# Angles on GpSimd, later modulation pieces, and one reciprocal for a pair of softmax heads, in a two-block transformer kernel

## The edit

The masked scores are reduced with a factor of minus the head's scale and a minimum, so that the result is the exponential's bias at once, and the exponential takes a scale of -1. The reciprocal (and the gate factor) is taken for a pair of heads in one instruction, and both heads' weights are announced together. The angle operations move from VectorE to GpSimd, spelled with multiply and subtract; the sine moves from unit 2 to unit 5, and VectorE waits for it just ahead of the rotation. Layer 0 takes two steps beside each unit, its modulation pieces 5 to 8 are asked for later, and piece 9 with its four steps moves into the up-projections of queries, keys and values.

```diff
-        IN_STEPS = [[2, 2, 2, 4, 4] + [2] * 5, [0, 4, 4, 4] + [2] * 6]
-        IN_OUT = [{2: 4, 3: 5, 5: 6, 6: 7, 8: 8, 10: 9}, {2: 4, 3: 5, 4: 6, 6: 7, 8: 8, 10: 9}]
+        IN_STEPS = [[2] * 10, [0, 4, 4, 4] + [2] * 6]
+        IN_OUT = [{2: 4, 4: 5, 6: 6, 8: 7, 10: 8}, {2: 4, 3: 5, 4: 6, 6: 7, 8: 8, 10: 9}]
...
             for u in range(2):
                 plain(*[cols_piece(w_uq[l], k0, k0 + 2, (UQ_W * u, UQ_W * u + UQ_W)) for k0 in range(0, QR // P, 2)])
+                for _ in range(0 if l else 2):
+                    ada_piece()
...
-        LATE_AT = 2
+        LATE_AT, SINES_AT = 2, 5
...
+            def angles_of_positions():
+
+                pool.wait_ge(pos_ready, 1)
+                for t in range(T):
+                    pool.tensor_scalar(trig[:, 2, 32 * t:32 * t + 24], cst[:, C_INV:C_INV + 24], posc[:, t:t + 1], None, ALU.mult)
+                    link(pool.tensor_scalar(trig[:, 2, 32 * t + 24:32 * t + 32], cst[:, C_INV + 24:C_INV + 32],
+                                            posc[:, 2 + t:3 + t], None, ALU.mult))
+                turnsn, part_of = tiny[:, 16:80], stat[:, 24:88]
+                for a, ahead in ((1, 0.0), (0, 0.25)):
+                    link(pool.tensor_scalar(turnsn, trig[:, 2, :], 1 / TWO_PI, ahead, ALU.mult, ALU.add))
+                    link(pool.tensor_scalar(turnsn, turnsn, ROUNDER, None, ALU.add))
+                    link(pool.tensor_scalar(turnsn, turnsn, -ROUNDER, None, ALU.add))
+                    src = trig[:, 2, :]
+                    for part in (PI_A, PI_B, PI_C):
+                        link(pool.tensor_scalar(part_of, turnsn, part, None, ALU.mult))
+                        link(pool.tensor_tensor(trig[:, a, :], src, part_of, ALU.subtract))
+                        src = trig[:, a, :]
...
+                pool.sem_inc(angles, 1)
...
                 rstd_parts(IN_TURN)
+                if l == 0:
+                    angles_of_positions()
                 rstd(12, QR)
...
                     linear((for_dve, for_dve), lambda c, t: lat(6 + c)[:, t * P:(t + 1) * P])
+                if l == 0:
+                    modulation(9)
...
-                                ins = act.activation(sm[:, n, cols], sm[:, n, cols], ACT.Exp, scale=jobs[i]["scale"],
+                                ins = act.activation(sm[:, n, cols], sm[:, n, cols], ACT.Exp, scale=-1.0,
                                                      bias=mx[:, n, t:t + 1], accum_out=rs[:, n, t:t + 1])
...
             def late_parameters():
-                columns_out((2, 3, 4, 5), (104, 104, 120, 120))
-
                 seen.more(angles)
...
                     if l == 0 and u == LATE_AT:
+                        columns_out((2, 3, 4, 5), (104, 104, 120, 120))
+                    if l == 0 and u == SINES_AT:
                         late_parameters()
...
-                                                               scale=1.0, scalar=-3e38, op0=ALU.add, op1=ALU.max,
+                                                               scale=-j["scale"], scalar=3e38, op0=ALU.add, op1=ALU.min,
                                                                accum_out=mx[:, n, t:t + 1])
                             link(ins)
                             dve.sem_inc(for_dve.read, 1)
-                            dve.tensor_scalar(mx[:, n, :], mx[:, n, :], -j["scale"], None, ALU.mult).then_inc(s_masked, 1)
+                            dve.sem_inc(s_masked, 1)
...
-                            link(dve.reciprocal(rs[:, n, :], rs[:, n, :]))
-                            gate = j["heads"][e]["gate"]
-                            if gate is not None:
-                                g = gn[:, 1, :].rearrange("p (t n) -> p t n", t=T)[:, :, gate]
-                                link(dve.tensor_tensor(rs[:, n, :], rs[:, n, :], g, ALU.mult))
-                            dve.sem_inc(weights_ready, 1)
+                        gate0, gate1 = [hd["gate"] for hd in j["heads"]]
+                        if gate0 is None:
+                            dve.reciprocal(pair, pair).then_inc(weights_ready, 2)
+                        else:
+                            link(dve.reciprocal(pair, pair))
+                            g = gn[:, 1, :].rearrange("p (t n) -> p n t", t=T)[:, gate0:gate1 + 1:gate1 - gate0, :]
+                            dve.tensor_tensor(pair, pair, g, ALU.mult).then_inc(weights_ready, 2)
...
             def late_parameters():
...
-                for t in range(T):
-                    dve.tensor_scalar(trig[:, 2, 32 * t:32 * t + 24], cst[:, C_INV:C_INV + 24], posc[:, t:t + 1], None, ALU.mult)
...
-                dve.sem_inc(angles, 1)
+                dve.sem_inc(pos_ready, 1)
                 seen.more(c_exp, 1)
-                seen.more(sines)
...
+                if l == 0:
+                    seen.more(sines)
                 kpe = proj[:, :, QR + KVR:SB0].rearrange("p t (h e) -> p t h e", h=1)
...
                 features_out(pcol[:, l, 16:24])
+                for _ in range(0 if l else 2):
+                    ada_step()
                 split_unit()
...
                     read(for_dve, dve.tensor_copy(qmla[:, 1, u * UQ_W:(u + 1) * UQ_W], b[:, 0:UQ_W]))
+                    for _ in range(2 if u == 0 and l == 0 else 0):
+                        ada_step()
...
+                if l == 0:
+                    modulation_out(l, 9)
```

More of the change, by code:

```diff
@@ L158, in two_blocks @@
         tiny = sb("tiny", [P, 80])
-        stat = sb("stat", [P, 24])
+        stat = sb("stat", [P, 88])
         mx = sb("mx", [P, NSM, T])
@@ L263, in two_blocks @@
         pos_cast = sem("pos_cast")
+        pos_ready = sem("pos_ready")
         angles = sem("angles")
@@ L658, in diagonal @@
                                    fill=0.0, base=0, channel_multiplier=-1).then_inc(told, 1)
+            def angles_of_positions():
[14 more added lines that the diff above has]
+                        src = trig[:, a, :]
+                    if ahead:
+                        link(pool.tensor_scalar(trig[:, a, :], trig[:, a, :], TWO_PI * ahead, None, ALU.add))
+                    link(pool.tensor_scalar(trig[:, a, :], trig[:, a, :], PI_SAFE, -PI_SAFE, ALU.min, ALU.max))
+                pool.sem_inc(angles, 1)
             pool.memset(qz[:, :, :], 0.0).then_inc(zeroed, 1)
@@ L1941, in softmax_heads @@
                             dve.sem_inc(for_dve.read, 1)
-                            dve.tensor_scalar(mx[:, n, :], mx[:, n, :], -j["scale"], None, ALU.mult).then_inc(s_masked, 1)
+                            dve.sem_inc(s_masked, 1)
                     if 1 <= i < len(jobs) + 1:
                         j = jobs[i - 1]
-                        for e in range(2):
-                            n = (2 * (i - 1) + e) % NSM
+                        n0 = 2 * (i - 1) % NSM
+                        pair = rs[:, n0:n0 + 2, :]
+                        for n in (n0, n0 + 1):
                             seen.more(s_exp)
@@ L1953, in softmax_heads @@
                                                                    accum_out=rs[:, n, t:t + 1])
-                                link(ins)
-                            link(dve.reciprocal(rs[:, n, :], rs[:, n, :]))
-                            gate = j["heads"][e]["gate"]
-                            if gate is not None:
-                                g = gn[:, 1, :].rearrange("p (t n) -> p t n", t=T)[:, :, gate]
-                                link(dve.tensor_tensor(rs[:, n, :], rs[:, n, :], g, ALU.mult))
-                            dve.sem_inc(weights_ready, 1)
+                        if j["weight"]:
+                            link(ins)
+                        gate0, gate1 = [hd["gate"] for hd in j["heads"]]
[5 more added lines that the diff above has]
+                            dve.tensor_tensor(pair, pair, g, ALU.mult).then_inc(weights_ready, 2)
                     if fill is not None and i - 1 in fill:
```

## The computation

```python
def rope_tables(positions, rot_dim, dtype):
    inv = ROPE_THETA ** (-jnp.arange(0, rot_dim, 2, dtype=jnp.float32) / rot_dim)
    ang = positions.astype(jnp.float32)[..., None] * inv
    return jnp.cos(ang)[:, None].astype(dtype), jnp.sin(ang)[:, None].astype(dtype)

# first block, each of 2 layers
mod = c_act @ w_ada[l] + b_ada[l]                  # 1024 -> 6 * 1024
shift1, scale1, gate1, shift2, scale2, gate2 = jnp.split(mod, 6, axis=-1)
hdn = modulate(rmsnorm(x, norm1_g[l]), shift1, scale1)
proj = hdn @ w_in[l]                               # latents, heads, gates
q = to_heads(rmsnorm(q_lat, q_norm_g[l]) @ w_uq[l], N_HEADS_MLA)
kv = to_heads(rmsnorm(c_kv, kv_norm_g[l]) @ w_ukv[l], N_HEADS_MLA)
# rope on q_pe, k_pe; softmax(q k^T * scale) v under a causal mask: 8 latent heads and
# 8 MoBA heads (one block of keys here), and 8 stick-breaking heads between them;
# then the gated sum of three output products, w_out, and a squared-ReLU feed-forward

# second block, each of 2 layers: softmax heads again (forgetting, gated sparse, dilated)
def masked_softmax(scores, mask):
    s = jnp.where(mask, scores, NEG_INF_2)
    m = jnp.max(s, axis=-1, keepdims=True)
    e = jnp.where(mask, jnp.exp(s - m), 0.0)
    den = jnp.maximum(jnp.sum(e, axis=-1, keepdims=True), 1e-30)
    return e / den, m + jnp.log(den)
o = gb[..., 0:1] * o_c + gb[..., 1:2] * o_s + gb[..., 2:3] * o_w
```

## Where the time went without the edit

| | |
|---|---|
| median of 3 runs | 1762.75 us (1761.47 to 1767.28) |
| profiled execution | 1765.69 us, span 1764.0 us |
| TensorE matmul busy | 1697.8 us (96%) |
| VectorE busy | 1180.5 us (67%) |
| ScalarE busy | 836.3 us (47%) |
| GpSimd busy | 125.9 us (7%) |
| TensorE clock granted, whole run | 0.988 |
| DMA | 323.71 MB, mean 184 GB/s |

### One profiled run, no edit

The page is one execution under the profiler, slowest core; times in us unless marked ns, Lnnn a source line. Parts: engine busy times, 40 slices in busy tenths (PEclk is TensorE's granted clock), DMA queues, the critical chain, the costliest instruction groups (busy, mean ns, idle before and its releaser), DMA issues. The chain is left out here.

```text
span 1764.0 us, 24759 instructions
## 1 busy us (share of the span) xinstructions
PE 1697.8 (96%) x9275; PEld 1381.1 (78%) x9275; DVE 1180.5 (67%) x2156; ACT 836.3 (47%) x1473; POOL 125.9 (7%) x271
## 2 busy tenths in 40 slices
PE   6899999999999999999999999999999999999998
PEld 3787676589887796774799878766998787669986
DVE  6787555866866875657745675655788766657885
ACT  3335364355443352652455353464554544645552
POOL 1000011000000000210000010141000100410000
PEclk8999999999999999999999999899999999999999
DMA  9787424557854975326465646604665466036652
GB/s 340 273 292 240 144 82 142 181 190 265 298 177 153 351 265 173 120 96 215 144 217 189 193 143 225 169 1 141 206 183 187 158 215 179 1 121 215 187 184 84
DMA packets 185913, 323.71 MB, mean 184 GB/s; under 512 B 13541, under 2 KB 101185, under 8 KB 185793
## 3 DMA queue, kind: packets, MB, share of 16 engines
q1 hardware_dynamic: 183200, 320.54, 55.8%
q10 hardware_dynamic: 2592, 1.57, 0.3%
HBM read 321.02 MB, written 1.05 MB: 183 GB/s over the span
## 5 line engine op out<-in xcount | busy, mean ns | idle before, releaser
L1747 DVE TENSOR_TENSOR ring_r<-ring,high 128x1024 fp32r<-128x1024 f32 (+3 forms) x382 | 450.6, 1195 | 274.3 <-ACT high L1323 265.8
L1323 ACT ACTIVATE high<-ring 128x1024 fp32r<-128x1024 f32 (+3 forms) x382 | 393.0, 1037 | 483.1 <-PE bank L701 345.7
L701 PE MATMUL bank<-ring_r,featT_r 128*128 128x512 f32 (+3 forms) x864 | 330.5, 383 | 0.0
L701 PE MATMUL bank<-high,featT_r 128*128 128x512 f32 (+3 forms) x680 | 265.8, 391 | 7.2 <-DVE ring_r L1747 4.6
L701 PE MATMUL bank<-featT_r,high 128*128 128x256 f32 x960 | 272.6, 284 | 0.0
L701 PE MATMUL bank<-featT_r,ring_r 128*128 128x256 f32 x960 | 271.6, 283 | 0.0
L701 PE MATMUL bank<-oT_r,high 128*128 128x256 f32 x960 | 271.6, 283 | 0.0
L701 PE MATMUL bank<-high,oT_r 128*128 128x512 f32 (+3 forms) x680 | 258.2, 380 | 0.0
L701 PE MATMUL bank<-high,gates_r 128*128 128x512 f32 x736 | 230.0, 390 | 3.4 <-DVE ring_r L1747 2.6
L701 PEld LDWEIGHTS bank<-featT_r,high 128*128 128x128 f32 x960 | 184.2, 192 | 1.0 <-DVE ring_r L1747 0.7
L701 PEld LDWEIGHTS bank<-oT_r,high 128*128 128x128 f32 x960 | 184.2, 192 | 0.3 <-issue 0.2
(11 more groups left out here) (259 smaller groups left out, 2232.9 us busy)
## 6 DMA issues: line engine op xcount, KB each, us to landing
ring<-in_w_ff SPq DMA_DIRECT2D x128, 512.0 KB, 4.8
ring<-in_w_ada SPq DMA_DIRECT2D x96, 512.0 KB, 5.7
ring<-in_w_up SPq DMA_DIRECT2D x176, 256.0 KB, 3.3
ring<-in_w_in SPq DMA_DIRECT2D x64, 464.0 KB, 5.7
ring<-in_w_in SPq DMA_DIRECT2D x48, 512.0 KB, 5.5
ring<-in_w_in SPq DMA_DIRECT2D x48, 474.0 KB, 4.9
ring<-in_w_down SPq DMA_DIRECT2D x44, 512.0 KB, 3.4
ring<-in_w_out SPq DMA_DIRECT2D x24, 512.0 KB, 5.2
```

The costliest lines, as they stand in the source:

```text
L701: ins = pe.matmul(o, a, b, start=start, stop=stop, skip_group_check=True)
L1323: act.activation(it["high"], it["raw"], ACT.Copy).then_inc(high_ready, 1)
L1747: dve.tensor_tensor(it["low"], it["raw"], it["high"].bitcast(F32), ALU.subtract).then_inc(low_ready, 1)
```

## On the chip

New time over old: 0.9971, so close to no change.

The changed kernel takes 1758.97 us (median of 9 runs, 1757.23 to 1760.85) against 1764.72 us for the kernel before (median of 9 runs, the three of the page before among them, 1761.47 to 1767.28): 5.75 us less, a ratio of 0.9971 with a 95% interval of 0.9962 to 0.9981. The forecast was 9.0 us less.

A forecast was written before the change was run, and what follows sets the result against it. TensorE was taken to bound the kernel; 7.3 us for the wait and slow clock plus 2.6 us for softmax made 9.9 us, less 0.9 us for DMA: 1762.75 - 9.0 = 1753.7 us, between 1748.5 and 1759 us.

The forecast's parts named there:

- main term: First input projection, at modulation piece 5: TensorE's 4.9 us wait and 2.4 us of slow clock go, 7.3 us.
- the softmax term: Softmax stages: scaling of the maximum and a reciprocal per pair saved, 1.3 us for each of two layers, 2.6 us.
- the four moved accumulation steps of modulation piece 9: Query up-projection: the four steps moved there land where VectorE idles, counted as 0.
- The 0.9 us that the prediction gave back to DMA behind the gap: Behind the closed gap: DMA moves 321 GB/s at a share of 0.92, so 0.9 us of gain was subtracted.
- the way to the other side: TensorE waits for DMA instead and softmax pairs start GpSimd later; gain and loss cancel at about 1763 us; same 0.11.

## Review

### Why the prediction was right in its main term and wrong in its size

**The main cause of the 5.75 us is that TensorE no longer waits for modulation piece 5.** Before, it stood 4.92 us in the first input projection until VectorE had summed that piece, and the clock granted over the 7 us behind was 0.66 on the mean. After the change no wait stands ahead of the matmuls of piece 5, TensorE is busy for 7.00 of 7.00 us from 88 us on at a clock of 1.00, and the up-projections begin 8.30 us earlier, 7.5 us when the 0.81 us of matmuls that moved behind them are taken off. Of these, 4.92 us are the wait; the other 2.6 us are put down to the clock, as TensorE's other waits up to there stayed the same within 0.1 us. The prediction had added a wait of 4.9 us and 2.4 us for the slow clock to 7.3 us, and this step was right. The clock was at the lower of its two levels (1.2 and 2.4 GHz) when TensorE started again: the two matmuls behind the gap took 2.04 us, and after the change 1.02 us; 0.66 is a mean over both levels. The Trainium skill, "TensorE: Matmul & The Clock Gate", section "What's actually happening", has the throttled state as the default and activity as what releases it. The trace agrees: 0.66 behind 4.92 us of idle time, 1.00 without it.

**Which part closes the gap: either one.** The prediction named the move of the angles and the later request together. With the angles put back on VectorE the kernel took 1759.62 us and no wait for the accumulator was left; with the modulation pieces put back and the angles on GpSimd it took 1758.29 us and the accumulator was done 0.75 us ahead of its use. The piece was late by 4.92 us, and both the angles (4.4 us of VectorE, then 1.41 us of waiting for ScalarE) and asking one weight unit later (at 93.19 us, against 83.67 us with the pieces put back) cover that. With only the softmax heads put back as they were, the kernel took 1758.76 us, as fast as with the whole change, so the gain comes from these moves and not from the softmax. Doing both added nothing that could be measured.

**The step that failed most: the softmax term, sized at 2.6 us, gave nothing that could be measured.** The prediction took the multiply that scales the maximum as holding back the next operation for 0.08 us, and this and a reciprocal less for each pair as time off the loop: 1.3 us in each of the second block's two layers. With the softmax heads of before in the changed kernel, the time was 1758.76 us against 1758.97 us with the new ones. The stage kept its length, from first mask to last multiply on GpSimd: 50.66 us in both layers with the new heads, 50.73 and 50.48 us with the old heads in the changed kernel. The traces show two reasons. First, the way from mask to GpSimd did not get shorter. The multiply had overlapped the next head's mask for half of its 0.17 us, and it carried the semaphore that releases ScalarE. Without it, the increment stands alone in VectorE's queue, and from one head's mask to the next it is 0.92 us instead of 0.87 us in the turns compared. The joint reciprocal and gate factor are passed on together, so from the first mask of a pair to GpSimd's start on the pair before it, it is 2.42 us on the mean of seven turns, where it was 2.30 us. Second, VectorE does not set the pace of the stage alone. Its busy time fell from 34.13 to 27.46 us, and its wait for TensorE's scores rose from 7.1 to 12.6 us. The idle time ahead of the reciprocal is put down to ScalarE in the trace, but ScalarE had ended that pair's exponentials at least 2.1 us earlier; that it is the queue's own semaphore instructions is read from the timeline, not shown by a run.

**The second step that failed: the four moved accumulation steps of modulation piece 9 were counted as 0 and cost 1.4 to 1.8 us.** VectorE did idle in the up-projections, but the loads of the moved piece go ahead of the gate weights and of the key and value weights in the DMA order, and two of the steps ahead of a copy that frees a bank. With loads and steps left out, the up-projections took 22.45 us instead of 24.27 us. With only the arithmetic left out they took 23.01 us. So about 0.6 us belongs to the loads. The steps have the rest, 0.8 to 1.3 us, as the stage took 23.80 to 24.27 us in the four kernels that hold both. One part of it is seen directly: TensorE waits 0.44 us for a bank until VectorE, busy with two of the steps, has copied it out, and this wait is gone with the arithmetic left out. The prediction looked at VectorE's idle time in the stage, and not at what stands behind the new steps in the queues.

**The 0.9 us that the prediction gave back to DMA behind the gap** was not needed there: from 100 to 130 us TensorE is busy for 30.00 us of 30.00 us with DMA at a share of 0.84. That it brought the forecast nearer to the result was luck.

Put together from one profile of each kernel: 7.5 us gained, 1.7 us lost in the up-projections, and about 0 in the softmax stages make 5.8 us; measured were 5.75 us. The stages behind shift by more than that difference from profile to profile, so the close match is in part luck. Of the way to the other side that the prediction named, TensorE waiting for weights instead did occur, but in the up-projections and at 0.87 us, not in the closed gap. The other half, GpSimd starting later because both exponentials of a pair must be done, did not: they had ended at least 2.1 us before the reciprocal.

### What to carry to other kernels

When TensorE waits for one accumulator, find how late it is and take the smallest of the moves that covers it; a second remedy for the same wait buys nothing and can cost elsewhere. Deleting an operation that overlaps its neighbour and carries a semaphore need not shorten the chain: measure from release to release, not in busy time, and look whether the engine that is freed only waits longer for another. Before moving work into an engine's idle time, look at what queues behind it there, in the engine and in the DMA order of its operands.

### What the runs showed of the hardware

On GpSimd the angles are slow: its 25 operations begin at 76.88 us and end at 94.63 us, 17.75 us, where the chain on VectorE, 19 operations with multiply and add fused in some, took 4.4 us. First and last rows of GpSimd's timeline in the kernel after:

```profile
76.88 0.37 POOL L667 TENSOR_SCALAR trig<-cst,posc 128x24 f32<-128x24 f32 x1 [64.71 <-DVEq L2028]
...
89.85 1.38 POOL L677 TENSOR_SCALAR stat<-tiny 128x64 f32<-128x64 f32 x1
...
94.39 0.24 POOL L682 TENSOR_SCALAR trig<-trig 128x64 f32<-128x64 f32 x1
```

One operation on 64 elements took 0.24 to 1.38 us there and about 0.20 us on VectorE. The Trainium skill, "GPSIMD Engine Reference", section "4.1 Engine selection", sends elementwise work to VectorE and calls operations of one input roughly line-rate on GpSimd; in this trace operations of one input are among the slowest, and the measurement decides. Single spans on GpSimd are rough in the profile, and why they differ this much was not tested; the 17.75 us from first to last do not hang on them. It costs nothing here: ScalarE takes the sine at 107.26 us, 12.6 us after the last of them. And DMA carried 375 GB/s over the 7 us from 88 us on in the kernel with the old pieces and angles on GpSimd, above the 321 GB/s that the forecast had taken for a stretch near its limit.
